# The last two output products of an FFN stage, taken bank by bank, with the last y split by ScalarE and VectorE

## What was changed

The last step's y has its low part subtracted on VectorE instead of GpSimd, and both parts stand ahead of the split of unit 32 in the programs of ScalarE and VectorE. TensorE then waits for that y and for units 31 and 32 together, and finishes each bank with both units before the next. `onto_last_two` was there already, for another stage. Both of its units are given back (`w_used`) in the last bank.

```diff
@@ ScalarE, ffn step
-                    if late or not causal:
+                    if (late or not causal) and s0 != FF_STEPS - 1:
                         after(u + 1, i)
...
                     nc.scalar.activation(pair(y_hi[:, y_slot(s0)], 0), pair(qk, 3), ACT.Copy).then_inc(sems["yhi"], 1)
+                    if s0 == FF_STEPS - 1:
+                        after(u + 1)
                     if s0 and late and s0 != FF_STEPS - 2:
                         after(u + 2, i)
@@ VectorE, ffn step
                     V.tensor_tensor(pair(qk, 3), pair(qk, 2), up, ALU.mult).then_inc(sems["ymul"], 1)
+                    if s0 == FF_STEPS - 1:
+                        a = y_slot(s0)
+                        dve.wait_ge(sems["yhi"], FF_STEPS * f + FF_STEPS)
+                        V.tensor_tensor(y_lo..., ALU.subtract).then_inc(sems["ffy"], 1)
                     if late:
                         after(u + 1, i)
@@ GpSimd, ffn
-                for s0 in (FF_STEPS - 2, FF_STEPS - 1):
-                    a = y_slot(s0)
-                    pool.wait_ge(sems["yhi"], FF_STEPS * f + s0 + 1)
-                    low(...).then_inc(sems["ffy"], 1)
+                a = y_slot(FF_STEPS - 2)
+                pool.wait_ge(sems["yhi"], FF_STEPS * f + FF_STEPS - 1)
+                low(...).then_inc(sems["ffy"], 1)
@@ TensorE, ffn
-                for s0 in range(FF_STEPS - 3, FF_STEPS):
-                    pe.wait_ge(sems["ffy"], FF_STEPS * f + s0 + 1)
-                    onto(s, 0, ub + 22 + s0, y_parts(y_slot(s0)), False, s0 == FF_STEPS - 1)
+                pe.wait_ge(sems["ffy"], FF_STEPS * f + FF_STEPS - 2)
+                onto(s, 0, ub + 30, y_parts(y_slot(FF_STEPS - 3)), False, False)
+
+                pe.wait_ge(sems["ffy"], FF_STEPS * f + FF_STEPS)
+                onto_last_two(s, 0, ub + 31, [y_parts(y_slot(FF_STEPS - 2)), y_parts(y_slot(FF_STEPS - 1))])
```

More of the change, by code:

```diff
@@ L1020, in step @@
                     V.tensor_tensor(pair(qk, 3), pair(qk, 2), up, ALU.mult).then_inc(sems["ymul"], 1)
+                    if s0 == FF_STEPS - 1:
+                        a = y_slot(s0)
+                        dve.wait_ge(sems["yhi"], FF_STEPS * f + FF_STEPS)
+                        V.tensor_tensor(pair(y_lo[:, a], 0), pair(qk, 3), pair(y_hi[:, a], 0).bitcast(F32), ALU.subtract)\
+                            .then_inc(sems["ffy"], 1)
                     if late:
@@ L1455, in ffn @@
                     low(pair(y_lo[:, 0], 0), pair(qk, 3), pair(y_hi[:, 0], 0)).then_inc(sems["ffy"], 1)
-                for s0 in (FF_STEPS - 2, FF_STEPS - 1):
-                    a = y_slot(s0)
-                    pool.wait_ge(sems["yhi"], FF_STEPS * f + s0 + 1)
-                    low(pair(y_lo[:, a], 0), pair(qk, 3), pair(y_hi[:, a], 0)).then_inc(sems["ffy"], 1)
+                a = y_slot(FF_STEPS - 2)
+                pool.wait_ge(sems["yhi"], FF_STEPS * f + FF_STEPS - 1)
+                low(pair(y_lo[:, a], 0), pair(qk, 3), pair(y_hi[:, a], 0)).then_inc(sems["ffy"], 1)
             def to_h(s, src):
```

## The program it belongs to

```python
D_FF = 2816
def conv_ffn(h, w_in, conv_w, conv_b, w_out):          # FFN 0 and 1: convolution on u and g
    z = causal_dwconv(h @ w_in, conv_w, conv_b)
    u, g = jnp.split(z, 2, axis=-1)
    return (jax.nn.gelu(g) * u) @ w_out
...
    h = rms_norm_2(x, g_ffn)                           # in each hybrid layer: convolution on a only
    a = depthwise_conv(h @ w_ffn_gate, conv_w, conv_b)
    x = x + (jax.nn.gelu(a) * (h @ w_ffn_up)) @ w_ffn_down

    e = rms_norm_2(pe @ w_ple_proj, g_ple)
    g = jax.nn.sigmoid(rms_norm_2(x, g_ple_in) @ w_ple_gate)
    return x + g * e
```

## Baseline

| What | Before |
|---|---|
| Time, median of 3 runs (lowest to highest) | 1668.65 us (1659.91 to 1679.38) |
| Time of the profiled execution | 1664.42 us |
| Its span in the trace | 1662.6 us |
| TensorE matmul, busy | 1575.0 us, 95% of the span |
| VectorE, busy | 1128.6 us, 68% |
| ScalarE, busy | 900.5 us, 54% |
| GpSimd, busy | 182.8 us, 11% |
| Mean granted TensorE clock | 0.981 of full speed |
| Chain that ended last | PE 78%, DVE 8%, issue 7%, ACT 6% |

### One profiled run, no edit

How to read it: one execution, slowest core, us unless ns; L and a number is a source line. 1 busy time by engine, 2 the same in 40 slices (tenths; PEclk the granted TensorE clock), 3 DMA queues, 4 the chain that set the end, 5 groups by cost and what they waited for, 6 DMA issues and landing times.

```text
span 1662.6 us, 30241 instructions
## 1 busy us (share of the span) xinstructions
PE 1575.0 (95%) x12828; PEld 1520.2 (91%) x12828; DVE 1128.6 (68%) x1349; ACT 900.5 (54%) x1199; POOL 182.8 (11%) x110
## 2 busy tenths in 40 slices
PE   6889999988999999999999999997999999999998
PEld 6879999888999998888889999997979889899998
DVE  5638777777877778658546765678567745676567
ACT  5536555576755546546563654465535655554445
POOL 0130121101012110000013100011000002110011
PEclk9989999999999999999999999998999999999999
DMA  7324655443455544523224555553523323465552
GB/s 265 128 84 176 203 178 197 137 147 127 166 190 181 198 163 145 175 102 102 102 97 163 180 181 199 177 178 127 178 102 120 110 85 127 172 199 188 192 184 102
DMA packets 37548, 258.73 MB, mean 156 GB/s; under 512 B 4544, under 2 KB 5184, under 8 KB 6592
## 3 DMA queue, kind: packets, MB, share of 16 engines
q1 hardware_dynamic: 37008, 255.33, 45.0%
q10 hardware_dynamic: 432, 1.84, 0.3%
HBM read 256.10 MB, written 1.05 MB: 155 GB/s over the span
## 4 chain that ended last, share of the span: by engine, by line
PE 78%; DVE 8%; issue 7%; ACT 6%; DMA 1%; POOL 1%; ACTq 0%; POOLq 0%; DVEq 0%
PE bank L1532 23%; PE bank L1534 22%; PE bank L1533 22%; DVE w_lo L891 3%; PE bank L1780 3%; PE bank L1742 2%; ACT w_hi L442 2%; PE bank L1761 2%; DVE h_lo L906 1%; DMA raw<-W 1%; PE bank L1692 1%; DVE qk L1200 1%; PE bank L1715 1%; PE bank L1877 1%; PE bank L1576 1%
## 5 line engine op out<-in xcount | busy, mean ns | idle before, releaser
L1532 PE MATMUL bank<-h_hi,w_hi 128*128 128x256 f32 x2640 | 754.5, 286 | 36.8 <-DVE w_lo L891 15.6
L1534 PE MATMUL bank<-h_hi,w_lo 128*128 128x256 f32 x2640 | 744.4, 282 | 0.0
L1533 PE MATMUL bank<-h_lo,w_hi 128*128 128x256 f32 x2640 | 744.0, 282 | 0.0
L891 DVE TENSOR_TENSOR w_lo<-raw,w_hi 128x2048 fp32r<-128x2048 f32 x239 | 553.9, 2319 | 237.2 <-ACT w_hi L442 236.3
L442 ACT ACTIVATE w_hi<-raw 128x2048 fp32r<-128x2048 f32 x239 | 457.0, 1912 | 356.6 <-PE bank L1534 288.0
L1532 PEld LDWEIGHTS bank<-h_hi,w_hi 128*128 128x128 f32 x2640 | 501.1, 190 | 50.1 <-issue 21.3
L1534 PEld LDWEIGHTS bank<-h_hi,w_lo 128*128 128x128 f32 x2640 | 503.5, 191 | 0.0
L1533 PEld LDWEIGHTS bank<-h_lo,w_hi 128*128 128x128 f32 x2640 | 500.9, 190 | 0.3
L1532 PE MATMUL bank<-y_hi,w_hi 128*128 128x256 f32 x1008 | 287.5, 285 | 1.4 <-POOL y_lo L1449 1.3
L1534 PE MATMUL bank<-y_hi,w_lo 128*128 128x256 f32 x1008 | 284.1, 282 | 0.0
L1533 PE MATMUL bank<-y_lo,w_hi 128*128 128x256 f32 x1008 | 284.1, 282 | 0.0
(11 more groups left out here) (221 smaller groups left out, 1383.1 us busy)
## 6 DMA issues: line engine op xcount, KB each, us to landing
raw<-W SPq DMA_DIRECT2D x239, 1024.0 KB, 4.9
wide<-RW ACTq DMA_DIRECT2D x1, 1280.0 KB, 8.7
x<-XT SPq DMA_DIRECT2D x1, 1024.0 KB, 5.1
OUT<-x SPq DMA_DIRECT2D x4, 256.0 KB, 2.0
wide<-CON SPq DMA_DIRECT2D x1, 768.0 KB, 12.2
val<-PE_T ACTq DMA_DIRECT2D x2, 256.0 KB, 5.2
vec<-VEC SPq DMA_DIRECT2D x1, 394.0 KB, 3.0
con<-CON SPq DMA_DIRECT2D x1, 256.5 KB, 7.0
```

Source lines behind the costliest of these rows:

```text
L891: V.tensor_tensor(w_lo[:, n0 % NW], raw[:, n0 % NRAW], w_hi[:, n0 % NW].bitcast(F32), ALU.subtract)\
L1532: T.matmul(out, w[0], a[0], start=start, stop=False, **kw)
L1533: T.matmul(out, w[0], a[1], start=False, stop=False, **kw)
L1534: return T.matmul(out, w[1], a[0], start=False, stop=stop, **kw)
```

## Timing with the edit

Run time went up by 2.3%.

| What | Before | After |
|---|---|---|
| Time, median | 1665.98 us (4 runs) | 1706.43 us (4 runs) |
| Ratio to before, 95% interval | | 1.0229 (1.0160 to 1.0297) |
| The same kernels in a later set of runs: median | 1669.01 us (9 runs) | 1707.75 us (4 runs) |
| Ratio in that set | | 1.0247 (1.0227 to 1.0268) |
| Span in the trace | 1662.6 us | 1703.8 us |

The kernel became about 40 us slower. TensorE does the same 12,828 matmuls; it stands longer, and some of the matmuls run at half clock.

A forecast was written before the change was run, and what follows sets the result against it. TensorE was taken to bound the end of an FFN, covering the last y and split with unit 31. From 1668.65 us, whose profiled execution was 4 us lower, 2 x 7.5 + 2 x 5.75 = 26.5 us gave 1694 us, range 1680 to 1708.

The forecast's parts named there:

- Standing at the hybrid FFNs: At the end of each of two hybrid FFNs TensorE stands about 5 us, with 2 to 3 us more: 7.5 us each.
- Standing at the first two FFNs: At the ends of FFN 0 and 1: 5.9 us of standing where TensorE worked before; 5.5 to 6 us taken for each.
- the next stage's h: After FFN 0 and 1, h already waited for ScalarE and will again, behind unit 34's split; no separate size.
- Why the next stage is held: After hybrid FFNs, unit 34 needs unit 31's buffer, returned 1.4 us before the end instead of 5.68; 2 to 3 us more.
- Early adds to x win nothing: At the stage boundary, bank-by-bank order lets adds to x run early, but unit 34 holds the h behind them; no size.
- the sum: Over the four FFN ends: 2 x 7.5 + 2 x 5.75 = 26.5 us.
- The way to no slowdown that was named: Only the y chain, about 1.5 us, delays TensorE at each end; early adds return it: about 1669 us; within 1%, chance 0.20.

## Afterwards

### Why the prediction was right in direction and mechanism, and some 12 us short

The main cause of the slowdown: TensorE's products of the second-last output unit now wait for the last y and for the split of the last unit, which they used to cover. With TensorE's old order put back and the rest of the change kept, the kernel took 1678.2 us against 1672.9 us (ratio 1.0036); with the change whole it took 1706.4 us (1.0229, and 1.0247 in a repeat).

- **Standing at the hybrid FFNs: right.** The forecast was about 5 us for the last y and the split, and 2 to 3 us more in the next stage. The changed kernel's trace shows 5.0 us for the last unit's low part, and then 2.9 and 2.8 us before the second weight unit of the gated embedding.
- **Standing at the first two FFNs: right to half a microsecond.** The forecast was 5.9 us; the trace shows 6.4 and 6.0 us, and a second execution of the changed kernel 6.0 and 6.4 us, so the difference is not one of the place. The forecast that the next stage's h would again wait for ScalarE held as well: 2.5 us at both, against 2.9 and 1.5 before.
- **Why the next stage is held: right for the change, incomplete as a mechanism.** The prediction put the second wait on the weight buffer that is given back late. Giving that buffer back late in the kernel before, with nothing else changed, does bring a second wait of 3.1 us and costs 0.4%. But with the new order on ScalarE and VectorE alone and no late return, there is a second wait of 2.6 us too: the later split of the last unit holds the raw buffer, and ScalarE waits for a transfer instead. With TensorE's new order alone, which has the late return and not the later split, it is 2.8 us. There are two sufficient causes, and removing one does not remove the wait.
- **Early adds to x win nothing: right, as far as the trace shows.** They ran ahead, but ScalarE stood 13.25 us for the held buffer before it made h at the end of FFN 0. No run freed that buffer with the early adds kept.
- **What the sum left out is the clock after the standing.** The prediction summed 26.5 us of standing, all at full matmul speed, and forecast 1694 us; the kernel slowed by 40.5 us to 1706.4 us. Standing at the four ends grew by 28.7 us, near the sum. TensorE's busy time grew by another 13.6 us with the same 12,828 matmuls, about 8 us of it around the four ends. After each of the new waits of 5 us or more the granted clock was 0.50 (1.2 of 2.4 GHz) for some 3 to 6 us, and matmuls started 0.22 us apart and not 0.12. With 40 products that nothing reads in the first wait of each end the clock stayed at 1.00 there, the span was 7.9 us shorter, and the slowdown was 25.9 us (1698.9 against 1672.9 us). The remaining 5 us of busy time lies in stretches that the change does not touch; why they differ between executions is open. The Trainium skill says in "TensorE: Matmul & The Clock Gate", Part 1, that half rate is the array's default and activity releases it. The trace agrees with its two levels, 0.50 and 1.00. The start-to-start rule that the Trainium skill gives in the same part makes an estimate of 213 ns for 256 columns at the low level. The trace has 210 to 220 ns.
- **The range held with some luck.** It ended at 1708 us, 1.6 us above the median of 1706.4 and 0.25 us above that of the later set; its width took in a cost that the sum didn't have.
- **The way to no slowdown that was named** (the last unit split in time, so that only y delays TensorE) was nearly run: with TensorE's new order alone, and the split ahead of y as before, the hybrid FFNs waited just 2.1 us, but the first two still waited 6.1 and 5.7 us, now for y itself, and the kernel took 1699.3 us against 1672.9 us.

What also stays open is how the 0.4% that the kernel with only the new y and split order lost divides; its later weight split, with second waits of 2.6 and 2.7 us at the hybrid FFNs, is the visible part, and no run isolates it.

### What to carry to other kernels

Before two products are merged into one bank-by-bank pass, ask what the first of them was covering: its start moves to the readiness of the last input of either, and its buffer's return moves to the end of both. Finishing banks early only pays if the work behind the banks isn't held by something else, here a weight buffer in front of it in ScalarE's program. And price a new wait of TensorE at more than its length: here about 29 us of standing came with about 8 us of slower matmuls at the same places.

### What the runs showed of the hardware

Whether the clock falls after a wait isn't read from the wait's length alone. After each of the new waits of 5.0 to 6.4 us the granted clock was 0.50. After shorter ones it went both ways: with TensorE's new order alone it stayed at 1.00 after 2.1 us at the first hybrid FFN and fell after 2.1 us at the second; in the changed kernel it was 0.50 after 2.9 us in the first embedding (27 matmuls in 5.8 us) and stayed at 1.00 after 2.8 us in the second (48 in 5.8 us); with the late return alone it stayed at 1.00 after 3.1 us. Products that nothing reads, put into the long waits, were enough to keep it at 1.00 there.

A full granted clock is not one pace either: the same matmuls of the second hybrid FFN, up to its last step, took 148.4 us in one trace and 151.9 us in another, at 1.00 in both. Why is not known.
